# Split weights for the later tokens' output projection, and one weight load moved later in the opening

**Profiler page.** One profiled execution on the slowest core, in us unless ns is written; L12 is line 12 of the kernel. 1 busy time (PEld: TensorE's weight loads), 2 busy tenths in 40 slices (PEclk: granted clock), 3 DMA queues, 4 the chain that ended last, 5 costly groups with the idle time before them and its releaser, 6 DMA issues.

```text
span 2586.6 us, 37764 instructions
## 1 busy us (share of the span) xinstructions
PE 2503.1 (97%) x15409; PEld 2089.5 (81%) x15409; DVE 1362.0 (53%) x1820; ACT 750.7 (29%) x1268; POOL 1495.5 (58%) x1375
## 2 busy tenths in 40 slices
PE   7999999999999999999999999999999999999998
PEld 4987988877778878888877889887777678888777
DVE  5622276453678776555574453337655788411341
ACT  5401333422456421111120123133522564111200
POOL 3533488423324527666679436448734456688896
PEclk9999999999999999999999999999999999999999
DMA  9524321314215625343433463212222246333231
GB/s 316 155 73 127 82 72 64 88 58 112 64 58 179 214 90 147 114 130 115 119 103 120 122 212 101 70 49 84 76 58 72 78 160 207 107 98 98 81 97 67
DMA packets 379633, 286.98 MB, mean 111 GB/s; under 512 B 10581, under 2 KB 339897, under 8 KB 378950
## 3 DMA queue, kind: packets, MB, share of 16 engines
q1 hardware_dynamic: 377296, 281.76, 36.5%
q10 hardware_dynamic: 1558, 2.72, 0.3%
q0 software_dynamic: 608, 0.09, 0.0%
HBM read 253.07 MB, written 29.36 MB: 109 GB/s over the span
## 4 chain that ended last, share of the span: by engine, by line
PE 80%; DVE 10%; POOL 4%; ACT 3%; issue 1%; DMA 1%; SPq 0%; DVEq 0%; ACTq 0%; POOLq 0%
PE ps L563 18%; PE ps L565 17%; PE ps L564 17%; PE ps L1334 3%; PE ps L791 3%; PE ps L613 2%; PE ps L615 2%; PE ps L614 2%; POOL w_lo L1500 2%; DVE ffl L2660 2%; ACT arena L1833 2%; PE ps L918 1%; PE ps L1270 1%; PE ps L822 1%; PE ps L859 1%
## 5 line engine op out<-in xcount | busy, mean ns | idle before, releaser
L1497 POOL TENSOR_TENSOR w_hi<-ring,tiny 128x512 fp32r<-128x512 f32 x480 | 542.9, 1131 | 919.6 <-PE ps L565 609.0
L1500 POOL TENSOR_TENSOR w_lo<-ring,w_hi 128x512 fp32r<-128x512 f32 (+1 forms) x568 | 805.5, 1421 | 82.4 <-ACT w_hi L1711 44.7
L563 PE MATMUL ps<-hh,w_hi 128*128 128x512 f32 (+1 forms) x2288 | 828.7, 362 | 8.5 <-DVE hl L2152 4.1
L565 PE MATMUL ps<-hh,w_lo 128*128 128x512 f32 (+1 forms) x2288 | 806.8, 353 | 0.0
L564 PE MATMUL ps<-hl,w_hi 128*128 128x512 f32 (+1 forms) x2288 | 806.7, 353 | 0.0
L563 PEld LDWEIGHTS ps<-hh,w_hi 128*128 128x128 f32 x2288 | 434.8, 190 | 104.5 <-issue 27.3
L565 PEld LDWEIGHTS ps<-hh,w_lo 128*128 128x128 f32 x2288 | 434.1, 190 | 60.8
L564 PEld LDWEIGHTS ps<-hl,w_hi 128*128 128x128 f32 x2288 | 435.4, 190 | 55.7 <-issue 0.5
L2005 ACT ACTIVATE arena<-ps,vec 128x768 f32<-128x768 f32 (+1 forms) x44 | 39.1, 888 | 423.8 <-PE ps L565 423.8
L1833 ACT ACTIVATE arena<-ps,tiny,vec 128x768 f32<-128x768 f32 (+1 forms) x120 | 108.7, 906 | 182.4 <-DVE tiny L2383 182.3
L2669 DVE SCALAR_TENSOR_TENSOR arena<-ps,vec,arena 128x511 f32<-128x511 f32 x66 | 43.6, 661 | 220.1 <-ACT arena L2005 219.3
(11 more groups left out here) (281 smaller groups left out, 3796.8 us busy)
## 6 DMA issues: line engine op xcount, KB each, us to landing
ring<-in_w_in SPq DMA_DIRECT2D x118, 512.0 KB, 4.1
ring<-in_w_mod SPq DMA_DIRECT2D x96, 512.0 KB, 3.9
ring<-in_w_up SPq DMA_DIRECT2D x88, 512.0 KB, 4.4
ring<-in_w_down SPq DMA_DIRECT2D x48, 512.0 KB, 3.6
ring<-in_w_out SPq DMA_DIRECT2D x32, 512.0 KB, 4.2
logits<-arena SPq DMA_DIRECT2D x32, 384.0 KB, 2.6
arena<-logits SPq DMA_DIRECT2D x32, 384.0 KB, 4.5
ring<-in_w_down SPq DMA_DIRECT2D x24, 384.0 KB, 3.1
```

The source lines that it names most:

```text
L563: pe.matmul(acc, wh[:, offset + k], hi[:, n, x:y], start=n == 0, stop=False)
L565: mm = pe.matmul(acc, wl[:, offset + k], hi[:, n, x:y], start=False, stop=n == whole - 1)
L1497: pool.tensor_tensor(wh[:, 0:count], w, one[:].unsqueeze(2).to_broadcast([P, count, P]), ALU.mult).then_inc(*up("w_lead", ("lead", key, j)))
L1500: pool.tensor_tensor(wl[:, 0:count], w, wh[:, 0:count].bitcast(F32), ALU.subtract).then_inc(*up("w_split", ("split", key, j)))
```

**Starting point.**

| what | value |
|---|---|
| median of three runs | 2585.21 us |
| profiled execution: time / span | 2588.45 us / 2586.6 us |
| granted TensorE clock, mean | 0.995 |
| TensorE matmul busy | 2503.1 us, 97% |
| weight load busy | 2089.5 us, 81% |
| VectorE busy | 1362.0 us, 53% |
| ScalarE busy | 750.7 us, 29% |
| GpSimd busy | 1495.5 us, 58% |
| chain that ended last: PE, DVE, POOL, ACT, DMA | 80%, 10%, 4%, 3%, 1% |

**Task.**

```python
def merge_branches(ys, gate_logits, w_branch, w_out):
    b, t, _ = gate_logits.shape
    g = jax.nn.sigmoid(gate_logits.reshape(b, t, N_BRANCH, D_MODEL))
    m = g[:, :, 0] * (ys[0] @ w_branch[0])
    for i in range(1, N_BRANCH):
        m = m + g[:, :, i] * (ys[i] @ w_branch[i])
    return m @ w_out
...
    mod_l = (jax.nn.silu(c) @ w_mod[l] + b_mod[l])[:, None, :]
    ...
    hl = modulate(rms_norm(x, norm1[l]), sh1, sc1)
    ...
    x = x + g1 * y_l
    x = x + g2 * conv_ffn(modulate(rms_norm(x, norm2[l]), sh2, sc2), w_up[l], conv_w[l], conv_b[l], w_down[l])
```

**Change tried.** The last 256 tokens' output projection is done with split weights too: the branch sum is split over all tokens (`mh`, `ml`), the unsplit copy `m_late` goes, and the second-pass tiles are led by ScalarE, four of them before the first normalisation and four in it. The first two tiles of the up projection are led by ScalarE instead of GpSimd. In the opening, `FIRST` is loaded behind the second slice of the third group instead of the second group, and two steps of the fourth group's modulation come one tile earlier.

```diff
-            order += [("msl", l, g, kk)] + ([FIRST] if (g, kk) == (OPENING[1], 1) else [])
+            order += [("msl", l, g, kk)] + ([FIRST] if (g, kk) == (OPENING[2], 1) else [])
...
-    return key[0] == "out" or (key[0] == "wb" and key[2] >= 2)
+    return key[0] in ("out", "oraw") or (key[0] == "wb" and key[2] >= 2) or (key[0] == "up" and key[2] < 2)
...
-    return key[0] not in ("mod", "msl", "slice", "dctx", "oraw")
+    return key[0] not in ("mod", "msl", "slice", "dctx")
...
-                    if each and key == FIRST and n == 1:
+                    if each and key == FIRST and n == 0:
                         modulation_turned(OPENING[-1])
...
-                    pe.wait_ge(*at(("landed", key)))
-                    for k in range(KT):
-                        mm = pe.matmul(psum(key)[:, 0:z - y], raw(key)[:, k], m_late[:, k, y:z], start=k == 0, stop=k == KT - 1)
-                    mm.then_inc(*up("pe_raw", ("used", key), ("full", key)))
+                    for j in range(2):
+                        pe.wait_ge(*at(("split", key, j)))
+                        product(psum(key)[:, 0:z - y], key, j, mh, ml, y, z, first=KT // 2 * j).then_inc(
+                            *up("pe_half", ("half", key, j), *([("full", key)] if j else [])))
...
             def rest_of_sum(l, u):
-                w = PARTS[l, 2]["first"][1]
+                w = W[l]
...
-            def norm_of(l, which, part, between={}):
+            def norm_of(l, which, part, between={}, leads={}):
...
                     if k in between:
                         features_out(1, between[k])
+                    if k in leads:
+                        lead(leads[k])
...
-                        if k == 1:
+                        if k == 0:
                             modulation_columns(more_shift)
...
-                    y = PARTS[l, 2]["first"][1]
-                    act.activation(m_late[:, u, y:w], m_sum[:, u % 2, y:w], ACT.Copy)
-                    act.activation(mh[:, u, 0:y], m_sum[:, u % 2, 0:y], ACT.Copy).then_inc(*up("lead_ready", ("mh", l, u)))
+                    act.activation(mh[:, u, 0:w], m_sum[:, u % 2, 0:w], ACT.Copy).then_inc(*up("lead_ready", ("mh", l, u)))
...
-                norm_of(l, 2, "first")
+                for u in range(KT // 2):
+                    lead(("oraw", l, u))
+                norm_of(l, 2, "first", leads={2 * n + 1: ("oraw", l, KT // 2 + n) for n in range(KT // 2)})
+                for c in range(2):
+                    lead(("up", l, c))
                 norm_of(l, 2, "second")
...
                 def rest_of_sum(u):
-                    y = PARTS[l, 2]["first"][1]
                     dve.wait_ge(*at(("mh", l, u)))
-                    dve.tensor_tensor(ml[:, u, 0:y], m_sum[:, u % 2, 0:y], mh[:, u, 0:y].bitcast(F32), ALU.subtract).then_inc(
+                    dve.tensor_tensor(ml[:, u, 0:w], m_sum[:, u % 2, 0:w], mh[:, u, 0:w].bitcast(F32), ALU.subtract).then_inc(
                         *up("rest_ready", ("ml", l, 0, u)))
```

More of the change, by code:

```diff
@@ L424, in bass_hybrid_backbone @@
         mh = nc.alloc_sbuf_tensor_at("mh", [P, KT, T], F32R, offset=arena_at + 4 * 8 * T)
-        m_late = arena[:, 8 * T:16 * T].rearrange("p (k t) -> p k t", t=T)
         ml = nc.alloc_sbuf_tensor_at("ml", [P, KT, T], F32R, offset=arena_at + 4 * 16 * T)
```

**Effect.** Slower: a run takes 0.86% more time than it did.

The changed kernel takes 2608.34 us in the median of five runs (2604.09 to 2610.37), the kernel before 2585.21 us beside it: ratio 1.0086, 95% interval 1.0072 to 1.01, so 23 us slower. The profiled execution took 2604.09 us, span 2602.3 us, 15.7 us more than that of before.

A forecast was written before the change was run, and what follows sets the result against it. It took VectorE's chain behind the output projection to bound the kernel, with TensorE filling in: 2585.2 + 4.5 + 4 + 1.5 - 1 = 2594 us, shaded to 2591, between 2578 and 2599.

The forecast's parts named there:

- the longer chain: Output projection to second squares: VectorE's path was to lengthen, costing 4.5 us in layer 0 and 4 in layer 1.
- the main mechanism: Behind the output projection: VectorE's lengthened path sets the end, so less TensorE work lands ahead of its wait, lost.
- TensorE's saving: Output projection's second-pass tiles: 2.88 us instead of 3.48 each, 9.6 us less over 16 tiles, lost in waiting for VectorE.
- The late root: Before the first normalisation: ScalarE leads four tiles first, so the root comes one tile later, about 2.7 us per layer.
- GpSimd beside VectorE: In VectorE's chain: 14 split operations instead of 8, about 0.6 us each, 2 to 3 us more.
- The wider remainders of the branch sum: Branch sum in layer 1: remainder operations 256 columns wider each, adding 1 to 2 us.
- The opening: Start of the kernel: the moved load removes a DMA wait of 1.33 us, of which 1 us counted as gain.
- The shading: Final forecast: the sum of 2594 us lowered to 2591, since counts of contended operations were rough.

**Why the prediction was wrong: both terms of the longer chain were too small.**

The prediction was 2591 us, between 2578 and 2599, with slower as the likeliest side; 2608.34 us came out. The direction and the main mechanism were right, the forecast loss of 6 us was a quarter of the measured 23.

**Main cause.** Behind the output projection VectorE's chain (reciprocal, normalisation of the first tokens, residuals and squares of the last 256) sets the end, and TensorE fills in. The change makes this chain start later and run slower. In the profile the stretch from the branch projections to the second sum of squares grows by 9.5 us in layer 0 and 9.9 in layer 1: 9.7 of these 19.4 us are the later root, 7.7 the slower chain behind it, 2.0 lie ahead of the first squares. With the output projection's part of the change alone, the opening as before, the kernel took 2604.92 us, 21.4 more than before. With the root put one tile earlier and GpSimd's rest operations for these tiles cut to 8 of 128 columns the kernel took 2582.57 us against 2581.48 before: the loss was gone. That kernel has fewer full-length GpSimd operations in the chain than the kernel before (four against eight), so this shows the size of the two causes together, not that they are the only ones.

**TensorE's saving.** The prediction counted 9.6 us less work for TensorE (3.48 to 2.88 us per tile, 16 tiles) and said that it would be lost in front of the wait for VectorE. The runs agree: with the root earlier and the rest operations short TensorE waited 3.54 us (layer 0) and 4.49 us (layer 1) for VectorE, and the kernel was no faster than before (ratio 1.0005, 0.9993 to 1.0017).

**The late root, the first term that was too small.** The prediction said that ScalarE leads four tiles before the root, that the fourth waits for TensorE's second tile, and that this costs 2.7 us per layer. The order was right, the size was not: from the sum of squares to the reciprocal it took 4.9 and 4.8 us more (6.7 after 1.8, 6.0 after 1.1). 1.28 us of the difference is ScalarE's table load, which was left out; before, it ran while ScalarE waited for the squares, now it follows the last lead. With the fourth tile led behind the root instead the kernel took 2599.86 us, against 2604.92 with the output projection's part alone. The root came 4.8 and 3.3 us earlier, and 1.8 and 0.9 us of that was given back, as more splits then fell beside VectorE.

**GpSimd beside VectorE, the second term that was too small.** The prediction priced a split operation at 0.6 us of VectorE's time and the whole at 2 to 3 us per layer, though its own six added operations (14 instead of 8) at 0.6 us are 3.6. Measured were 3.5 and 4.2 us for four added operations (12 instead of 8), 0.9 and 1.0 us each. The price was taken from one pair of rows (0.75 and 1.41 us, both of 512 elements), but beside a split other operations of 512 elements grew to 1.65 to 1.77 us, and one of 256 elements grew from 0.42 to 1.39 us: about a microsecond more, for the short one as for the long one. Twelve additional GpSimd operations per layer in the kernel before, with nobody waiting for them, made it 19.8 us slower, and lengthened the chain by 1.1 and 0.8 us for each that fell into it. With the rest operations for these tiles short, the kernel took 2591.0 us, 14 to 17 us less than with the full ones. That is more than the change had added, as eight of twelve full-length operations leave the chain. Which of the two terms is the larger these runs do not settle.

**The wider remainders of the branch sum.** Counted as 1 to 2 us, in layer 1. There TensorE's wait ahead of the output projection grew from 1.95 to 3.20 us, which agrees, and the way to the first squares by 0.8 us in all. In layer 0 that way grew by 1.1 us for another reason, which the prediction did not have: beside the splits of the next tiles VectorE's two operations ahead of the first squares took 1.68 and 1.65 us instead of 0.69 each, and TensorE waited 1.55 us for them. With the rest operations short that wait was gone. The remainders were not taken out alone.

**The opening.** The prediction counted 1 us of gain from a removed DMA wait of 1.33 us. With the opening's part alone the time was 2583.73 us against 2583.5. The traces show why: TensorE is 0.6 us ahead at 27 us, and 0.9 us behind at 53 us, as it waits for VectorE's remainders of the first activations in between (1.83 us once).

**The shading.** The sum was 2594 us, and it was moved to 2591 because the counts were rough. The counts of operations were nearly right (12 in the chain, 14 counted); the price of one was too low. Both the sum and the shaded number lie far under the measured time.

**What stays open.** The profiled stretches add up to 19.4 us, the medians differ by 23. TensorE's clock falls to 1.2 GHz for 3.4 us, or two or three times that, and where it does so changes between executions. In the two stretches of the changed kernel it fell six times, each during or just behind a wait of TensorE of 1.9 to 4.9 us, in those of the kernel before never. The five executions of the changed kernel had a mean granted clock of 0.989 to 0.994, those of the kernel before, in the experiments, 0.994 to 0.999, at 2579.5 to 2589.5 us. How much of the 23 us comes from the clock was not measured; in the chain from the reciprocal on, where VectorE was busy for all but 1.4 us of each stretch, it can be little.

**What to carry to other kernels.**

Before work is taken off TensorE, look for which engine the next wait on TensorE names: here it was VectorE, and 9.6 us less of matmul were worth nothing. A GpSimd split cost 0.8 to 1.1 us when it fell into VectorE's chain, also where VectorE's own operations take 0.42 us, so a product with split weights in such a stretch has a price that no count of matmuls shows. And when an engine serves two queues in order, as ScalarE with its leads and its roots, put the instruction that starts the critical chain ahead of those that wait for buffers.

**What the runs showed of the hardware.**

- A residual of 128x256 with one operand in PSUM takes 0.48 us with and without GpSimd beside it; operations of the same size with both operands in SBUF go from 0.42 to between 0.87 and 1.39 us.
- TensorE's granted clock halves for 3.4 us at a time, or for two or three times that (6.8 us once in the changed kernel, 10.2 us once with the additional GpSimd operations). In four windows of 10 us it was 0.83 in one profiled execution and 1.00 in another, though the change does not touch these places. A single profiled execution can so be 6 us off, and only the medians settle a change of 0.3%.
- An unsplit float32 matmul of 128x256 takes 3.48 / 8 = 0.435 us, a float32r one 0.12 us, so three of the latter save 0.075 us; their cost is on other engines.
